# Delta-rule scan in two phases: chunk s is inverted while the state runs through chunk s-1

### What does this kernel compute?

```python
def rwkv7_scan(r, decay, k, v, kk, a, s0):
    '''RWKV-7 generalised delta rule. Inputs (B,T,H,N); s0 (B,H,N,N) indexed [value, key].'''
    def step(s, inp):
        r_t, w_t, k_t, v_t, kk_t, a_t = inp
        s_kk = jnp.einsum('bhvk,bhk->bhv', s, kk_t)
        s = (s * w_t[:, :, None, :] - s_kk[..., :, None] * (kk_t * a_t)[:, :, None, :]
             + v_t[..., :, None] * k_t[:, :, None, :])
        return s, jnp.einsum('bhvk,bhk->bhv', s, r_t)
...
    a = jax.nn.sigmoid(b_a0.astype(F32) + ba_lo @ b_a_up.astype(F32))
    kk = (bk * b_k_k).reshape(bsz, t, B_HEADS, B_HEAD_DIM)
    kk = kk / jnp.maximum(jnp.sqrt(jnp.sum(kk * kk, -1, keepdims=True)), 1e-12)
    kb = bk * (1.0 + (a - 1.0) * b_k_a)
...
        decay = jnp.exp(-B_DECAY_SCALE * jax.nn.sigmoid(b_w0[d] + jnp.tanh(w_lo) @ b_w_up[d].astype(F32))).reshape(shp)
```

### Which lines change?

`stage_rwkv_in` keeps the running sums of the unscaled logarithms; the factor -DECAY goes into the scale of ScalarE's exponentials. The backward sum is a scan over reversed tokens. The sums without the own token are gone: the scan stage reads the exponential one token further on, from a tile of 65 columns (`e12`). kk and `av` get a minus sign each, so that differences become sums.

In `stage_rwkv` a loop of eleven turns s does two things in each: grams and inversion of chunk s, and the state's pass through chunk s-1. Tiles that both read (`pri`, `gb`, `gk`, `vt`, `MT`, `dend`) are doubled. In TensorE's order the state's products stand between those of the grams and of the first level; on VectorE the state update stands behind the first level. Levels no longer subtract and mask: M takes the new blocks from PSUM by a predicated copy with the level's mask, and TensorE multiplies by the whole triangle `tri` (the masked gram). The copies of the third gram blocks, V, Z and U move to ScalarE. The stores of the context's state are waited for at the end of the stage.

```diff
-                lv.done(V.tensor_tensor(kk[:, j, :], kk[:, j, :], tmp[:, 1, :], ALU.mult))
+                lv.done(V.scalar_tensor_tensor(kk[:, j, :], kk[:, j, :], -1.0, tmp[:, 1, :], ALU.mult, ALU.mult))
...
-                lv.done(V.tensor_tensor(av[:, j, :], av[:, j, :], kk[:, j, :], ALU.mult))
-                for d in range(2):
-                    lv.done(V.tensor_scalar(ld[:, d, j, :], ld[:, d, j, :], -DECAY, None, ALU.mult))
-                    lv.done(V.tensor_tensor_scan(cum[:, d, j, :], rst, ld[:, d, j, :], 0.0, ALU.mult, ALU.add))
-                c64 = lambda v: v[:, 1, j, :].rearrange("p (c t) -> p c t", t=R64)
-                end = c64(cum)[:, :, R64 - 1:R64]
-                lv.done(V.tensor_copy(tmp[:, 0, 0:10].unsqueeze(2), end))
-                lv.done(V.tensor_tensor(cum[:, 1, j, :], ld[:, 1, j, :], cum[:, 1, j, :], ALU.subtract))
-                lv.done(V.tensor_tensor(c64(cum), c64(cum), tmp[:, 0, 0:10].unsqueeze(2).to_broadcast([P, 10, R64]), ALU.add))
-                for d in range(2):
-                    lv.done(V.tensor_tensor(ld[:, d, j, :], cum[:, d, j, :], ld[:, d, j, :], ALU.subtract))
+                lv.done(V.scalar_tensor_tensor(av[:, j, :], av[:, j, :], -1.0, kk[:, j, :], ALU.mult, ALU.mult))
+                V.tensor_tensor_scan(cum[:, 0, j, :], rst, ld[:, 0, j, :], 0.0, ALU.mult, ALU.add)
+                lv.done(V.tensor_tensor_scan(cum[:, 1, j, ::-1], rst, ld[:, 1, j, ::-1], 0.0, ALU.mult, ALU.add))
```

```diff
+                A.activation(e12[:, d, :, 1 - d:R64 + 1 - d], cum[:, d, :, t], ACT.Exp, scale=-DECAY)
+                A.activation(dend[n % 2][:, d, :].unsqueeze(2), cum[:, d, :, e:e + 1], ACT.Exp, scale=-DECAY)
+                A.activation(e3[:, d], cum[:, d, :, t], ACT.Exp, scale=DECAY).then_inc(ex_s[d], 1)
+            def unit(n, d):
+                A.activation(MT[n % 2][:, d], heads(i64), ACT.Copy).then_inc(mi_s[d], 1)
...
+            for s in range(NS + 1):
+                if s < NS:
+                    for d in range(2):
+                        act.wait_ge(gd_s[d], 2 * s + 1)
+                        if s >= 2:
+                            act.wait_ge(sq_s[d], 3 * (s - 1))
+                        A.activation(pairs_of(gb[s % 2][:, d, :, R64:]), block(d, 2), ACT.Copy)
+                        A.activation(pairs_of(vt[s % 2][:, d]), vblock(d), ACT.Copy).then_inc(ga_s[d], 1)
+                if s:
+                    for d in range(2):
+                        act.wait_ge(sq_s[d], 3 * s - 2)
+                        A.activation(Z[:, d], wb[d], ACT.Copy).then_inc(zc_s[d], 1)
+                if s < NS:
+                    for d in range(2):
+                        act.wait_ge(gd_s[d], 2 * s + 2)
+                        A.activation(pairs_of(gk[s % 2][:, d, :, 2 * R64:]), block(d, 2), ACT.Copy).then_inc(ga_s[d], 1)
+                if s:
+                    for d in range(2):
+                        act.wait_ge(sq_s[d], 3 * s - 1)
+                        A.activation(U[:, d], xb[d], ACT.Copy).then_inc(zc_s[d], 1)
```

```diff
+                        pe.wait_ge(x_s[d], n + 1)
+                        if n >= 2:
+                            pe.wait_ge(ys_s[d], n - 1)
+                        if n == 3:
+                            pe.wait_ge(so_s, d + 1)
...
+                        pe.wait_ge(lc_s[d], 10 * b + 10)
+                        pe.wait_ge(ss_s[d], states(b))
...
+                        pe.wait_ge(gd_s[d], 2 * n + 1)
+                        pe.wait_ge(ga_s[d], 2 * n + 1)
...
+                        pe.wait_ge(zc_s[d], 2 * b + 1)
+                        products(xb[d], MT[q][:, d], Z[:, d]).then_inc(sq_s[d], 1)
+                for l in range(1, 6 if n < NS else 2):
+                    for d in range(2) if n < NS else ():
                         pe.wait_ge(lc_s[d], 10 * n + max(2 * l - 2, 1))
-                        products(wb[d], et[:, d], M[:, d]).then_inc(lw_s[d], 1)
+                        products(wb[d], tri[:, d], M[:, d]).then_inc(lw_s[d], 1)
+                    if l == 1 and n < NS:
...
+                    if l == 1 and b >= 0:
+                        for d in range(2):
+                            pe.wait_ge(zc_s[d], 2 * b + 2)
...
```

VectorE in a turn, for each d:

```diff
+                    lv.done(V.copy_predicated(pairs_of(MT[p][:, d]), heads22(lvl[:, d, 0, :]).bitcast(INT), block(d, 0)))
+                    V.tensor_tensor(pairs_of(tri[:, d]), block(d, 0), heads22(mk[:, d, 0, :]), ALU.mult)
+                    V.transpose(flat(M[:, d]), flat(MT[p][:, d])).then_inc(lc_s[d], 1)
+                    V.tensor_tensor(pairs_of(gb[p][:, d, :, 0:R64]), block(d, 1), heads22(mk[:, d, 1, :]), ALU.mult).then_inc(gd_s[d], 1)
...
                         if l < 5:
-                            V.tensor_tensor(M[:, d], M[:, d], xb[d][:, 0], ALU.subtract)
-                            level(d, l + 1).then_inc(lc_s[d], 1)
+                            V.copy_predicated(M[:, d], heads(lvl[:, 1 - d, l, :]).bitcast(INT), xb[d]).then_inc(lc_s[d], 1)
                             dve.wait_ge(lc_s[d], 10 * n + 2 * l)
-                            V.transpose(flat(MT[:, d]), flat(M[:, d])).then_inc(lc_s[d], 1)
+                            V.transpose(flat(MT[p][:, d]), flat(M[:, d])).then_inc(lc_s[d], 1)
                         else:
-                            V.tensor_tensor(MT[:, d], MT[:, d], xb[d][:, 1], ALU.subtract).then_inc(lc_s[d], 1)
+                            V.copy_predicated(MT[p][:, d], heads(lvl[:, d, l, :]).bitcast(INT), xtb[d]).then_inc(lc_s[d], 1)
+                    if l == 1 and b >= 0:
+                        for d in range(2):
+                            state(b, d)
+                    if l in (3, 4) and n + 1 < NS:
+                        factors(n + 1, l - 3)
```

More of the change, by code:

```diff
@@ L1136, in stage_head_norm, with stage_rwkv_in @@
         return pe, act, dve, fetches
-    def stage_rwkv_in(pb, kk, av, ld, cum):
+    def stage_rwkv_in(pb, kk, av, cum):
+        ld = take(2, 4, T)
         wup, aup = take(512), take(512)
@@ L1230, in dve, with stage_rwkv @@
+                V.tensor_tensor_scan(cum[:, 0, j, :], rst, ld[:, 0, j, :], 0.0, ALU.mult, ALU.add)
+                lv.done(V.tensor_tensor_scan(cum[:, 1, j, ::-1], rst, ld[:, 1, j, ::-1], 0.0, ALU.mult, ALU.add))
             add(dve, 1)
         return pe, act, dve, fetches
-    def stage_rwkv(pb, kk, av, ex, cum, y, out_s):
-        pri = take(2, 4, 3 * R64)
+    def stage_rwkv(pb, kk, av, cum, y, out_s):
+        e12 = take(2, 4, R64 + 1)
+        e3 = rstd[:, 0:512].rearrange("p (d j t) -> p d j t", d=2, j=4)
+        pri = [take(2, 4, 3 * R64) for _ in range(2)]
@@ L1257, in stage_rwkv @@
[L1257 to L1261, removed]
+        tri = take(2, 4, R64)
+        gb = [take(2, 4, 2 * R64) for _ in range(2)]
+        gk = [take(2, 4, 3 * R64) for _ in range(2)]
+        vt = [take(2, 4, R64) for _ in range(2)]
+        M, W = take(2, 4, R64), take(2, 4, R64)
@@ new lines, in stage_rwkv @@
+        MT = [take(2, 4, R64) for _ in range(2)]
+        S = take(2, 4, R64)
+        dend = [take(2, 4) for _ in range(2)]
+        d4 = lambda v: v.rearrange("p (d j t) -> p d j t", d=2, j=4)
+        Z, U = d4(pb[:, 12, 0:512]), d4(pb[:, 14, 0:512])
+        sin = gk[1][:, :, :, 0:R64]
+        sav = rwkv_saved
+        two = lambda name: [sem(f"rw_{name}_{d}") for d in "fb"]
+        ex_s, x_s, g_s, gd_s, ga_s, lc_s, lw_s, wc_s, mi_s, sq_s, zc_s, ss_s, ys_s = (two(k) for k in (
+            "exp", "factors", "grams", "grams_masked", "grams_copied", "level_taken", "level", "w_copied", "unit_set",
+            "state_products", "state_copies", "state", "y_taken"))
@@ L1265, in stage_rwkv @@
         steps = [(8, 9)] + [(9, 8)] + [(k, 7 - k) for k in range(8)]
+        NS = len(steps)
+        states = lambda n: n + (1 if n >= 2 else 0)
         def gcol(d, j):
@@ L1291, in act @@
             for d in range(2):
                 exps(0, d)
-            for n in range(len(steps)):
+                unit(0, d)
+            for s in range(NS + 1):
[18 more added lines that the diff above has]
+                        A.activation(U[:, d], xb[d], ACT.Copy).then_inc(zc_s[d], 1)
+                if s == NS:
+                    continue
@@ L1346, in pe @@
                         if l < 5:
[L1347 removed]
+                            products(xb[d], MT[p][:, d], W[:, d]).then_inc(lw_s[d], 1)
                         else:
[L1349 to L1359 removed]
@@ L1377, in pe @@
-                if n == 1:
-                    for d in range(2):
-                        pe.wait_ge(sc_s[d], 4 * n + 5)
-                        for j in js:
-                            for h in hp:
-                                mm = E.matmul(wb[d][h, j, :], S[h, d, j, :], i64[h, :], start=True, stop=True)
-                    mm.then_inc(io_s, 1)
-        def dve(dve):
+                            products(xtb[d], W[:, d], MT[p][:, d]).then_inc(lw_s[d], 1)
+                    if b == 1 and l == 3:
+                        for d in range(2):
```

(25 more changed lines are left out.)

241 lines of the change are left out of this document (107 added, 134 removed).

### What does the profiler show before the change?

One profiled execution on the slowest core, in us unless ns is written; L12 is line 12 of the kernel. 1 busy time (PEld: TensorE's weight loads), 2 busy tenths in 40 slices (PEclk: granted clock), 3 DMA queues, 4 the chain that ended last, 5 costly groups with the idle time before them and its releaser, 6 DMA issues.

```text
span 3046.1 us, 52451 instructions
## 1 busy us (share of the span) xinstructions
PE 2492.1 (82%) x21552; PEld 2261.7 (74%) x21552; DVE 1399.3 (46%) x2542; ACT 870.9 (29%) x1577; POOL 0.2 (0%) x4
## 2 busy tenths in 40 slices
PE   4799398628888576999799499999984969999797
PEld 2799276226767266999799298888873959999796
DVE  2311734387787543222312458787885232222323
ACT  1322222211111013222311346565653132222211
POOL 0000000000000000000000000000000000000000
PEclk8899667559999798999899799999997989999898
DMA  5122424300000221222121233333340212222121
GB/s 193 51 74 76 138 88 146 97 18 6 3 3 3 73 83 35 76 76 76 53 70 57 82 87 95 94 94 90 97 130 4 69 42 63 75 76 76 51 69 53
DMA packets 319415, 216.50 MB, mean 71 GB/s; under 512 B 11640, under 2 KB 304902, under 8 KB 318854
## 3 DMA queue, kind: packets, MB, share of 16 engines
q1 hardware_dynamic: 260944, 179.66, 19.8%
q10 hardware_dynamic: 58294, 34.41, 3.8%
HBM read 205.74 MB, written 8.29 MB: 70 GB/s over the span
## 4 chain that ended last, share of the span: by engine, by line
PE 71%; DVE 21%; issue 3%; ACT 2%; DMA 1%; DVEq 1%; ACTq 1%; SPq 0%
PE bank L271 44%; PE bank L1991 10%; PE bank L1277 2%; PE bank L494 2%; DVE wide_low L289 1%; DVE arena L1419 1%; PE bank L2026 1%; DVE arena L1442 1%; PE bank L412 1%; ACT arena L487 1%; PE bank L2030 1%; DMA ring<-in_mod_w_dram 1%; DVE ring_low L2080 1%; DVE rstd L505 1%; PE bank L1179 1%
## 5 line engine op out<-in xcount | busy, mean ns | idle before, releaser
L271 PE MATMUL bank<-narrow_high,w_split 128*128 128x320 f32 x4096 | 774.0, 311 | 81.2 <-DVE w_split L279 81.2
L271 PEld LDWEIGHTS bank<-narrow_high,w_split 128*128 128x128 f32 x4096 | 648.2, 189 | 82.3 <-issue 82.3
L279 DVE TENSOR_TENSOR w_split<-ring,w_split 128x1024 fp32r<-128x1024 f32 (+1 forms) x192 | 229.4, 1202 | 596.7 <-ACT w_split L276 587.8
L271 PE MATMUL bank<-narrow_low,w_split 128*128 128x320 f32 x2048 | 469.6, 311 | 0.0
L271 PE MATMUL bank<-wide_high,w_split 128*128 128x320 f32 x1920 | 372.4, 316 | 85.5 <-DVE w_split L279 85.5
L276 ACT ACTIVATE w_split<-ring 128x1024 fp32r<-128x1024 f32 (+1 forms) x192 | 198.9, 1042 | 754.4 <-PE bank L271 409.4
L271 PEld LDWEIGHTS bank<-wide_high,w_split 128*128 128x128 f32 x1920 | 311.3, 194 | 87.5 <-issue 87.5
L271 PEld LDWEIGHTS bank<-narrow_low,w_split 128*128 128x128 f32 x2048 | 345.4, 189 | 0.0
L271 PE MATMUL bank<-wide_low,w_split 128*128 128x320 f32 x960 | 224.5, 316 | 0.0
L1991 PE MATMUL bank<-x_high,pair_high 128*128 128x320 f32 x768 | 187.2, 325 | 28.8 <-DVE ring_low L2080 28.7
L1648 DVE TENSOR_TENSOR arena<-arena,bank 128x640 f32 (+1 forms) x44 | 36.1, 821 | 369.0 <-PE bank L271 369.0
(11 more groups left out here) (353 smaller groups left out, 3102.9 us busy)
## 6 DMA issues: line engine op xcount, KB each, us to landing
ring<-in_mod_w_dram SPq DMA_DIRECT2D x96, 512.0 KB, 4.9
ring<-in_ffn_w_in_dram SPq DMA_DIRECT2D x88, 512.0 KB, 3.8
ring<-in_od_w_in_dram SPq DMA_DIRECT2D x48, 512.0 KB, 4.4
arena<-cumulative_decays ACTq DMA_DIRECT2D x80, 256.0 KB, 3.5
ring<-in_ev_w_in_dram SPq DMA_DIRECT2D x32, 512.0 KB, 3.8
ring<-in_ffn_w_out_dram SPq DMA_DIRECT2D x32, 512.0 KB, 3.9
ring<-in_od_w_out_dram SPq DMA_DIRECT2D x16, 512.0 KB, 4.1
ring<-in_ffn_w_out_dram SPq DMA_DIRECT2D x16, 384.0 KB, 3.3
```

Source lines behind the costliest of these rows:

```text
L271: mm = E.matmul(twin[pr][:, b, :], w_split[:, ws, w, k, :], r(k)[:, b * HT:(b + 1) * HT], start=st and n == 0, stop=en and n == 2)
L279: return V.tensor_tensor(w_split[:, ws, 1, 0:kt], ring[:, s, 0:kt], w_split[:, ws, 0, 0:kt].bitcast(F32), ALU.subtract)
```

### How fast was the old version?

| | us |
|---|---|
| median of three runs | 3042.19 |
| the profiled execution | 3047.85 |
| its span | 3046.1 |
| TensorE, VectorE, ScalarE busy in the span | 2492.1, 1399.3, 870.9 |

### What was predicted before the run?

VectorE was taken to bound the input stage, a chain between engines the scan. Savings of 18.8 (input), 1.6 (scan start) and 55.9 (scan) make 76.3 us: 3047.85 becomes 2971.5, with the median 5.7 lower 2966 us; range 2948 to 2998.

### What happened to the run time?

Faster: a run takes 2.9% less time than it did.

The changed kernel takes 2953.27 us (median of four runs, 2945.4 to 2962.85) against 3040.95 us (median of four, 3037.78 to 3044.2) for the kernel before: a ratio of 0.9713, with a 95% interval of 0.9679 to 0.9747. A second comparison, five rounds on one chip, gave 2957.99 against 3039.56 us, 0.9735 [0.9715, 0.9755]. The forecast was 2966 with a range of 2948 to 2998.

The account below looks back on a forecast made before the run.

Parts of the forecast that it names:

- What bounds: VectorE bounds the input stage, so removed instructions save 18.8 us; the scan is a chain passed between engines.
- The predicated copy: In the scan's levels, one copy from PSUM into M replaces subtract and mask, at 0.424 us.
- R1: Rival: predicated copy goes at the scan's rate, 0.69 us each, giving 2987 us; chance 0.12.
- R3: Slower rival: predicated copy goes at the reciprocal's rate, 1.66 us each, giving 3083 us; chance 0.03.
- A level: One level of the scan's inversion takes 2.49 us, against 3.12 before.
- A step: One step of the scan takes 27.6 us against 32.4, TensorE's queue running through with half a microsecond of cover.
- P1 to P6: TensorE's queue per step: grams, state-times-factors, second grams, MT times Z, first level product, state and output products; 14.6 us.
- R2: Rival: the two phases queue behind each other as new waits end late, 29.7 us a step, 2987 us; chance 0.09.
- Fill, states, drain: Scan's uneven parts: step 0 23.4 us, step 1 25.2, step 2 28.5, step 9 27.1, drain 6.5, first factors 1.5.
- R4: Slower rival: TensorE falls to its 1.2 GHz level throughout, some 195 us more, 3160 us; chance 0.02.
- The copies on ScalarE: Moving scan copies to ScalarE costs nothing per copy: 0.383 us there against 0.424 on VectorE.
- c: Price of one predicated copy in the scan's levels, taken as 0.424 us; the forecast's inner span allows 0.29 to 0.55.

Follow-up runs that it names:

- e8: Kernel before with the predicated-copy levels alone, no overlap, moved copies or new input stage: scan 304.47 us against 333.65, step 29.52.
- e3: Changed kernel with the old levels (sum, then mask as a second instruction): scan 308.61 us against 278.01, step 30.11, or 30.95 with a clock fall.
- e4: Changed kernel with the copies of V, third gram blocks, Z and U back on VectorE: scan 277.38 us against 278.01, step 27.52.
- e2: Changed kernel with phases not overlapped, the state passing through each chunk behind its own inversion: scan 293.08 us against 278.01, step 29.09.

### Why was the prediction right, step by step?

- *What bounds.* Right: the input stage was VectorE's alone, the scan a chain. Taking instructions out of the first gave their full price, 19.4 us for 18.8. The 0.6 us more come from the scans, which the prediction left as they were: the forward one has no wait behind it any more, and the next instruction starts 1.41 us after it instead of 1.53; behind the backward one it starts after 1.50.
- *The predicated copy.* Taken at 0.424 from a plain copy out of PSUM; it took 0.421 in 80 executions, 0.437 to 0.447 at the two other places. R1 (0.69) and R3 (1.66) fell with this row.
- *A level.* 2.49 forecast, 2.49 measured, and e8 shows the same loop in the old order (2.51). The sign "every 2.5 us from the third level on" was put wrongly: only the step from the second to the third takes 2.49. Behind the third and the fourth VectorE makes factors, and the next level follows after 2.96 and 2.95, as the prediction's own sum has it (1.63 + 1.34 = 2.97).
- *A step.* P1 to P6 14.6 forecast, 14.54 measured; the rest 13.0 forecast, 27.50 - 14.54 = 12.96 measured. In even steps TensorE never stood before P3 or P6, so R2 fell. But the cover was thinner at P6 than the half microsecond that the prediction names. ScalarE's time line of the step, direction b's last gram copy and then U of both directions:
```profile
780.34 0.38 ACT L1320 ACTIVATE arena<-bank 128x256 f32<-128x256 f32 x1 [0.92 <-DVE arena L1485]
780.62 0.65 ACT L1324 ACTIVATE arena<-bank 128x256 f32<-128x256 f32 x2
```
  The first U is written by about 780.62 + 0.38 = 781.00 and P6 starts at 781.20: 0.2 us, where the prediction's own figures (9.7 and 10.0) give 0.3; its 0.5 is the cover of P3.
- *Fill, states, drain.* Between the first grams of the steps: first factors and step 0 together 25.3 (24.9 forecast), step 1 25.15 (25.2), step 2 28.83 (28.5), steps 3 to 8 27.50 each (27.6), step 9 27.1 (27.1), drain 6.7 (6.5).
- *The clock.* 1.00 from 645 us on and no fall behind the stores: R4 did not happen. With the old levels in the same order (e3) the clock did fall, five times for 3.4 us, far from "throughout".
- *The copies on ScalarE.* That they cost nothing was right, and e4 adds what the sum could not see: the copies' place does not matter either way. ScalarE's rows are 0.384 us (L1311, L1320), as in the earlier trace rows, against 0.41 on VectorE in e4. The Trainium skill ("ScalarE: Activation LUTs", "Rules for kernel authors") sends simple element work to VectorE, for its speed in bf16; in these rows, float32 out of PSUM, the two engines differ by 0.03 us, and ScalarE is the faster.
- *Where the parts lie.* The prediction named levels, overlap and store wait together as 55.9. The runs part them: levels 29.2 (taken alone; some 26 at the full clock in the new order), overlap 15.1. The rest, 11.4, is e8 against e2 (304.47 and 293.08, both without overlap), of which 10 x (29.52 - 29.09) = 4.3 lies in even steps; the store wait, 3.53 us in e8, is in the other 7, whose further parts no run took singly.
- *The sum.* 76.3 forecast, 76.7 measured in the changed stretches. The time came out 12.7 us under the forecast because code behind the change gave 6.0 more, which no row of before could show, and for the rest by chance: code ahead, which the forecast held still, varies by 10 us between traces. With 76.7 + 6.0 = 82.7 for the change, the medians agree: 87.7 less in the first comparison (77 to 98 by its interval), 81.6 in the second (74 to 87). So the parts and their sum were right by the mechanism, while the 12.7 us are outside of it; that they left the median in the range, whose lower end lay 18 us under the forecast, is luck. The inner span, 2952 to 2980, does not quite follow from its own terms: c of 0.29 and 0.55 at 80 places and a doubled scan make it some 2955 to 2982. Nothing else hangs on it.

### What carries over to other kernels?

Write a repeating loop down as the sum of its handoffs, each from a row, before asking which engine is busiest: two VectorE instructions made one in such a loop gave 2.9 us a step alone and 2.6 beside the other phase. Laying a second phase beside the chain pays only what the engines idled there, so look next for the longest wait that the new order makes: here VectorE's 6.24 us, and putting the product it waited for ahead of work that is needed later gave 12 us more, in TensorE's order alone. Here VectorE had idle time in each turn, and moving its small copies elsewhere earned nothing.

### What was not expected of the hardware?

- An unchanged stage of the same program took 623, 616, 613 or 609 us depending on the kernel, within 0.4 us for the two kernels whose trace was repeated, and 330 idle waits far ahead on VectorE shortened it by 7 us. Gains of that size in a 3 ms kernel can come from code that nobody touched.
- A wait that is long fulfilled is not free: with 256 of them on TensorE the stretch from the scan to the next norm took 181.14 us, with 330 on VectorE 185.10, against 167.40 in the changed kernel's second trace, so some 0.054 us each (171.74 in its first trace, where other traces have 165 to 167, would make it 0.04); with both paddings it was 186.87, side by side.
- A running sum over reversed columns (1466 ns for 640) is no slower than a forward one (1491).
